# A two-layer block with an expert mixer on one core: the gates' one-hot products in the format of the other products

**Profile.** The page is one execution under the profiler, slowest core; times in us unless marked ns, Lnnn a source line. Parts: engine busy times, 40 slices in busy tenths (PEclk is TensorE's granted clock), DMA queues, the critical chain, the costliest instruction groups (busy, mean ns, idle before and its releaser), DMA issues.

```text
span 4327.2 us, 54714 instructions
## 1 busy us (share of the span) xinstructions
PE 4180.9 (97%) x19972; PEld 3472.2 (80%) x19972; DVE 1912.8 (44%) x3520; ACT 1328.1 (31%) x1663; POOL 1903.9 (44%) x1408
## 2 busy tenths in 40 slices
PE   8999989999999999999997999999999999999998
PEld 7888668888888767888776988777888888888887
DVE  3213543212220453220276553597798466653333
ACT  3222243223222233322332333333333322222222
POOL 4444334444444424444432535445323555555553
PEclk9999999999999999999898999999999999999999
DMA  3222112222222212222210003233455755543332
GB/s 136 97 97 90 59 69 96 95 101 88 97 97 97 81 59 78 97 97 97 82 61 20 1 21 108 98 132 131 139 192 199 249 193 194 194 155 127 116 126 78
DMA packets 130174, 469.65 MB, mean 109 GB/s; under 512 B 8320, under 2 KB 74112, under 8 KB 87552
## 3 DMA queue, kind: packets, MB, share of 16 engines
q1 hardware_dynamic: 49392, 351.29, 22.8%
q10 hardware_dynamic: 80656, 116.61, 7.9%
HBM read 409.15 MB, written 58.72 MB: 108 GB/s over the span
## 4 chain that ended last, share of the span: by engine, by line
issue 38%; PE 33%; POOL 23%; DVE 5%; DVEq 1%; ACT 0%; POOLq 0%; ACTq 0%
POOL w_lo L423 23%; PE bank L1075 9%; PE bank L1076 9%; PE bank L1077 9%; DVE hot L2642 1%; PE bank L1625 1%; PE bank L1643 1%; PE bank L1855 1%; PE bank L1639 1%; DVE hot L2645 1%; DVEq L2642 0%; DVE gk L2270 0%; DVE gv L2270 0%; DVE gq L2270 0%; DVE p_t L2294 0%
## 5 line engine op out<-in xcount | busy, mean ns | idle before, releaser
L423 POOL TENSOR_TENSOR w_lo<-raw,w_hi 128x512 fp32r<-128x512 f32 x1324 | 1803.9, 1393 | 2251.9 <-ACT w_hi L526 2251.8
L1075 PE MATMUL bank<-h_hi,w_hi 128*128 128x512 f32 x3232 | 1279.8, 396 | 37.5 <-POOL w_lo L423 20.8
L1077 PE MATMUL bank<-h_hi,w_lo 128*128 128x512 f32 x3232 | 1265.0, 391 | 0.0
L1076 PE MATMUL bank<-h_lo,w_hi 128*128 128x512 f32 x3232 | 1264.8, 391 | 0.0
L526 ACT ACTIVATE w_hi<-raw 128x2048 fp32r<-128x2048 f32 x331 | 632.4, 1911 | 1123.2 <-PE bank L1077 1097.8
L1075 PEld LDWEIGHTS bank<-h_hi,w_hi 128*128 128x128 f32 x3232 | 611.9, 189 | 172.0 <-issue 29.5
L1077 PEld LDWEIGHTS bank<-h_hi,w_lo 128*128 128x128 f32 x3232 | 610.8, 189 | 129.8
L1076 PEld LDWEIGHTS bank<-h_lo,w_hi 128*128 128x128 f32 x3232 | 611.8, 189 | 126.7 <-issue 1.7
L1075 PE MATMUL bank<-w_mix_hi,w_hi 128*128 128x512 f32 x1024 | 398.4, 389 | 0.9 <-ACT stage L885 0.9
L1077 PE MATMUL bank<-w_mix_hi,w_lo 128*128 128x512 f32 x1024 | 398.4, 389 | 0.0
L1076 PE MATMUL bank<-w_mix_lo,w_hi 128*128 128x512 f32 x1024 | 398.3, 389 | 0.0
(11 more groups left out here) (369 smaller groups left out, 4379.9 us busy)
## 6 DMA issues: line engine op xcount, KB each, us to landing
raw<-weights SPq DMA_DIRECT2D x331, 1024.0 KB, 4.8
g_store<-g_buf ACTq DMA_DIRECT2D x8, 4096.0 KB, 18.3
g_in<-g_store ACTq DMA_DIRECT2D x32, 1024.0 KB, 5.5
s_store<-stage ACTq DMA_DIRECT2D x44, 512.0 KB, 2.9
s_in<-s_store ACTq DMA_DIRECT2D x22, 1024.0 KB, 7.5
x<-x_in SPq DMA_DIRECT2D x4, 512.0 KB, 8.6
out<-x SPq DMA_DIRECT2D x8, 256.0 KB, 2.2
keys_sb<-keys ACTq DMA_DIRECT2D x1, 1024.0 KB, 4.7
```

Of the source, the lines that this page charges most:

```text
L423: pool.tensor_tensor(w_lo[:, slot, cols], raw[:, slot, cols], w_hi[:, slot, cols].bitcast(F32), ALU.subtract).then_inc(lo_written, 1)
L1075: pe.matmul(out_ap, w_hi[:, slot, cols], m_hi, start=start, stop=False)
L1076: pe.matmul(out_ap, w_hi[:, slot, cols], m_lo, start=False, stop=False)
L1077: return pe.matmul(out_ap, w_lo[:, slot, cols], m_hi, start=False, stop=stop)
```

**Timings so far.**

| | before |
|---|---|
| time, median of 3 runs | 4332.11 us |
| time of the profiled execution | 4329.36 us |
| its span | 4327.2 us |
| granted TensorE clock, mean | 0.982 |
| TensorE busy (matmuls) | 4180.9 us (97%) |
| VectorE busy | 1912.8 us (44%) |
| ScalarE busy | 1328.1 us (31%) |
| GpSimd busy | 1903.9 us (44%) |
| DMA rate over the span | 109 GB/s |

**Computes.**

```python
def _peer(h, w_q, sub_keys, u_tab, v_tab):
    ...
    scores = jnp.einsum("thpd,hpkd->thpk", qry, sub_keys.astype(jnp.float32))
    s_top, i_top = lax.top_k(scores, PEER_TOPK)
    ...
    best, pos = lax.top_k(cand, PEER_TOPK)
    idx = jnp.take_along_axis(cand_idx, pos, axis=-1)
    gate = jax.nn.softmax(best, axis=-1)
    ...
        u = u_tab[ib]
        act = jax.nn.gelu(jnp.einsum("td,thkd->thk", tb, u).astype(jnp.float32), approximate=False)
        vv = v_tab[ib]
        return jnp.einsum("thk,thkd->td", (gb * act).astype(vv.dtype), vv)
```

**Modification.** The one-hot matrices get the type F32R, and so does the gate in a high part; what the rounding leaves out (gate minus its high part) becomes a second matrix. Each token's gate matrix is now the sum of two F32R matmuls of 128x128 instead of one f32 matmul. VectorE writes three matrices per quad by four operations on 128x512 (two compares, two multiplies) with broadcast operands, instead of four operations on 128x128 and one on 128x512. One of them waits for the one before it. A chunk now holds four score tiles instead of two, so 32 score tiles run in the gate stage, 60 of the 64 tiles go ahead of time, and only the last two groups keep theirs. The loop of ScalarE over a chunk is unrolled.

```diff
@@ -61,8 +61,9 @@
 GROUPS = NKEYS // EG
 CHUNK = 64
 CHUNKS = TOKENS // CHUNK
-AHEAD = 22
+AHEAD = 30
 AHEAD_TILES = 2 * AHEAD
+assert AHEAD == GROUPS - 2
 CHOICE_TILES = 6
 QUAD_BUFS = 4
 QUADS = TOKENS // 4
...
@@ -256,7 +258,8 @@
 
 
         offset[0] = region
-        chosen = place("chosen", [P, 3, TOKENS], F32)
+        chosen = place("chosen", [P, 2, TOKENS], F32)
+        gate_hi = place("gate_hi", [P, TOKENS], F32R)
         numbers = place("numbers", [P, P], F32)
         stage = place("stage", [P, 2, 2, TOKENS], F32)
         kept = offset[0]
...
@@ -279,8 +282,12 @@
 
 
         offset[0] = kept
-        hot = place("hot", [P, QUAD_BUFS, 4, 2, P], F32)
+        hot_first = [place(f"hot_first{b}", [P, 4, P], F32R) for b in range(QUAD_BUFS)]
+        hot_hi = [place(f"hot_hi{b}", [P, 4, P], F32R) for b in range(QUAD_BUFS)]
         g_buf = place("g_buf", [P, 2, NKEYS, CHUNK], F32)
+        hot_lo = [place(f"hot_lo{b}", [P, 4, P], F32R, at=at)
+                  for b, at in enumerate((sq_at, sq_at + 4 * P * 4, tmp_at, region - 2 * TOKENS * 4))]
+        gate_lo = place("gate_lo", [P, TOKENS], F32, at=region - TOKENS * 4)
 
 
         offset[0] = kept
...
@@ -915,23 +922,20 @@
 
                 stored = [sem("gates_stored0"), sem("gates_stored1")]
                 for c in range(CHUNKS):
-                    for half in range(2):
-                        with act.Fori(0, CHUNK // 32) as i:
-                            c_ev.loop(i, 4)
-                            for b in range(4):
-                                q = CHUNK // 4 * c + CHUNK // 8 * half + b
-                                at = act.snap(i * 16 + (CHUNK // 2 * half + 4 * b))
-                                act.wait_ge(sem("quad_done"), i * 4 + (q + 1))
-
-                                if c >= 2:
-                                    act.wait_ge(stored[c % 2], 16 * (c // 2))
-                                else:
-                                    act.wait_ge(sem("late_landed"), 64 + 32)
-                                c_ev.up(act.activation(
-                                    g_buf[:, c % 2, :, bass.ds(at, 4)],
-                                    banks[quad_banks[b]][:, :].rearrange("p (t i) -> p i t", t=4), ACT.Copy))
-                        c_ev.end(CHUNK // 32)
-                        n = CHOICE_TILES * TT + 2 * c + half
+                    for quarter in range(4):
+                        for b in range(4):
+                            q = CHUNK // 4 * c + 4 * quarter + b
+                            at = 16 * quarter + 4 * b
+                            act.wait_ge(sem("quad_done"), q + 1)
+
+                            if c >= 2:
+                                act.wait_ge(stored[c % 2], 16 * (c // 2))
+                            else:
+                                act.wait_ge(sem("late_landed"), 64 + 32)
+                            c_ev.up(act.activation(
+                                g_buf[:, c % 2, :, at:at + 4],
+                                banks[quad_banks[b]][:, :].rearrange("p (t i) -> p i t", t=4), ACT.Copy))
+                        n = CHOICE_TILES * TT + 4 * c + quarter
                         stage_row(n, 0)
                         stage_row(n, 1)
                         store_tile(n)
...
@@ -1852,26 +1855,27 @@
                         at = q - QUAD_BUFS + 1
                         pe.wait_ge(sem("quad_stored"), at if i is None else i * PER_TRIP + at)
                     for n in range(4):
-                        ins = pe.matmul(banks[quad_banks[q % 4]][:, n * P:n * P + P], hot[:, q % 4, n, 1, :],
-                                        hot[:, q % 4, n, 0, :], start=True, stop=True)
+                        for second, part in enumerate((hot_hi, hot_lo)):
+                            ins = pe.matmul(banks[quad_banks[q % 4]][:, n * P:n * P + P], hot_first[q % 4][:, n, :],
+                                            part[q % 4][:, n, :], start=second == 0, stop=second == 1)
                     c_quad.up(ins)
 
                 PER_TRIP = CHUNK // 4
 
                 def chunk_quads(c, i=None):
 
-                    for half in range(2):
+                    for quarter in range(4):
                         for e in range(2):
-                            for n in range(4):
-                                quad(CHUNK // 4 * c + 8 * half + 4 * e + n, i)
+                            for n in range(2):
+                                quad(CHUNK // 4 * c + 4 * quarter + 2 * e + n, i)
                             for part in range(2):
-                                ahead_row(CHOICE_TILES * TT + 2 * c + half, e, part, i)
+                                ahead_row(CHOICE_TILES * TT + 4 * c + quarter, e, part, i, 4)
 
                 chunk_quads(0)
                 with pe.Fori(0, CHUNKS - 1) as i:
                     c_quad.loop(i, PER_TRIP)
-                    used.loop(i, 2)
-                    c_sa.loop(i, 2)
+                    used.loop(i, 4)
+                    c_sa.loop(i, 4)
                     chunk_quads(1, i)
                 for c in (c_quad, used, c_sa):
                     c.end(CHUNKS - 1)
...
@@ -1925,15 +1929,6 @@
                 v_products(AHEAD - 2)
                 s_products(AHEAD)
                 v_products(AHEAD - 1)
-                with pe.Fori(0, (GROUPS - AHEAD - 2) // 2) as i:
-                    used.loop(i, 8)
-                    c_s.loop(i, 4)
-                    c_v.loop(i, 12)
-                    for g in range(AHEAD, AHEAD + 2):
-                        s_products(g + 1, i)
-                        v_products(g, i)
-                for c in (used, c_s, c_v):
-                    c.end((GROUPS - AHEAD - 2) // 2)
                 s_products(GROUPS - 1)
                 v_products(GROUPS - 2)
                 v_products(GROUPS - 1)
...
@@ -2592,8 +2587,11 @@
 
                 def keep_chosen(t):
                     dve.wait_ge(sem("chosen_turned"), t + 1)
-                    c_cho.step(dve.tensor_copy(chosen[:, :, t * P:t * P + P],
-                                               banks[5][:, 0:3 * P].rearrange("p (a b) -> p a b", a=3)))
+                    at = slice(t * P, t * P + P)
+                    dve.tensor_copy(chosen[:, 0:2, at], banks[5][:, 0:2 * P].rearrange("p (a b) -> p a b", a=2))
+                    local.step(dve.tensor_copy(gate_hi[:, at], banks[5][:, 2 * P:3 * P]))
+                    c_cho.step(dve.tensor_tensor(gate_lo[:, at], banks[5][:, 2 * P:3 * P], gate_hi[:, at].bitcast(F32),
+                                                 ALU.subtract))
 
                 for t in range(TT):
                     dve.wait_ge(sem("key_scores_written"), 4 * t + 4)
...
@@ -2637,21 +2635,29 @@
                     if q >= QUAD_BUFS:
 
                         dve.wait_ge(sem("quad_done"), i * QUAD_BUFS + (q - QUAD_BUFS + 1))
-                    for n in range(4):
-                        at = slice(4 * q + n, 4 * q + n + 1) if i is None else bass.ds(dve.snap(i * (4 * QUAD_BUFS) + (4 * q + n)), 1)
-                        dve.tensor_scalar(hot[:, q % 4, n, 0, :], numbers[:, :], chosen[:, 0, at], chosen[:, 2, at],
-                                          ALU.is_equal, ALU.mult)
                     four = slice(4 * q, 4 * q + 4) if i is None else bass.ds(dve.snap(i * (4 * QUAD_BUFS) + 4 * q), 4)
-                    c_hot.up(dve.tensor_tensor(hot[:, q % 4, :, 1, :], numbers[:, None, :].to_broadcast([P, 4, P]),
-                                               chosen[:, 1, four, None].to_broadcast([P, 4, P]), ALU.is_equal))
+
+                    def over_keys(row):
+                        return row[:, four, None].to_broadcast([P, 4, P])
+
+                    first, hi, lo = hot_first[q % 4], hot_hi[q % 4], hot_lo[q % 4]
+                    every = numbers[:, None, :].to_broadcast([P, 4, P])
+                    local.up(dve.tensor_tensor(lo[:, :, :], every, over_keys(chosen[:, 0]), ALU.is_equal))
+                    dve.tensor_tensor(first[:, :, :], every, over_keys(chosen[:, 1]), ALU.is_equal)
+                    local.held()
+                    local.up(dve.tensor_tensor(hi[:, :, :], lo[:, :, :].bitcast(F32), over_keys(gate_hi[:, :].bitcast(F32)), ALU.mult))
+                    local.held()
+                    c_hot.up(dve.tensor_tensor(lo[:, :, :], lo[:, :, :].bitcast(F32), over_keys(gate_lo), ALU.mult))
 
                 for q in range(QUAD_BUFS):
                     hots(q)
                 with dve.Fori(0, QUADS // QUAD_BUFS - 1) as i:
                     c_hot.loop(i, QUAD_BUFS)
+                    local.loop(i, 2 * QUAD_BUFS)
                     for q in range(QUAD_BUFS, 2 * QUAD_BUFS):
                         hots(q, i)
-                c_hot.end(QUADS // QUAD_BUFS - 1)
+                for c in (c_hot, local):
+                    c.end(QUADS // QUAD_BUFS - 1)
 
 
                 chunked = lambda ap: ap.rearrange("p (c t) -> p c t", c=CHUNKS)
...
```

(13 more changed lines are left out.)

**Outcome.** About level: a run takes 0.21% less time than it did.

| | before | changed |
|---|---|---|
| median | 4331.56 us (13 runs, 4325.91 to 4333.6) | 4321.62 us (13 runs, 4317.93 to 4328.35) |
| ratio | 1 | 0.9979, 95% interval 0.997 to 0.9987 |
| span of the profiled execution | 4327.2 us | 4320.0 us |
| VectorE busy | 1912.8 us | 2080.2 us |
| TensorE records | 19972 | 19972 |

The changed kernel is 0.21% faster, about 10 us (5.6 to 13.0 by the interval).

What follows compares the result with a forecast made beforehand. The prediction took VectorE to bound the changed gate stage: 32 x 14.9 = 477 us plus some 15 us of TensorE waiting, 492 us against 473 us before, so +19 us, about 4352 us, range 4285 to 4445 us.

Steps and rivals of the forecast that it cites:

- VectorE bounds the new stage at 14.9 us per quarter: Gate stage: VectorE, at 14.4 to 15.4 us per quarter, sets the pace; 32 x 14.9 = 477 us.
- TensorE pays 15 us more for waiting: Gate stage: some 15 us added to 477 us because TensorE now waits for VectorE at the quads.
- operations 0.60 us apart: VectorE in a quarter: sixteen operations of 128x512, one following another 0.60 us later, so 9.6 us.
- 0.6 us for the dependent multiplies: VectorE in a quarter: about 0.6 us for the last multiply that waits on the one before it.
- 4.2 us lost to GpSimd per tile: Gate stage: GpSimd shuts VectorE out while writing w_lo, some 4.2 us per tile, 32 times after the change.
- 18.4 of the 18.66 us of a half chunk: Old gate stage: TensorE's own work, 10.9 us for the tile's products and about 7.5 us for the quads' half-products.
- The forecast's 473 us: Work before the change: sixteen half chunks, 299 us, plus sixteen further tiles in the last groups, 174 us.
- 18.4 us if it costs a whole f32 product: Slower rival, gate stage: narrow products at 0.234 us, TensorE 588 us, kernel about 4447 us; no chance of its own.
- The prediction's way to the faster side: Gate stage: broadcast operations don't collide with GpSimd, TensorE bounds at 12.7 to 13 us, about 4275 us; faster 0.31.

**Why the prediction was wrong.**

**Main cause of the measured outcome.** The kernel before worked in half chunks of one score tile and eight quads, and lost 0.62 us in each of 15 of them, 9.3 us in all, because TensorE waited for VectorE's one-hot matrices. The changed kernel works in quarters of one tile and four quads: there are 10.9 us of wide products for every four quads instead of every eight, so TensorE no longer runs out of quads. With that arrangement alone, in the old format, the kernel took 4321.31 us. With the old arrangement and less work for VectorE (one compare in place of four compare-and-multiply operations, so the gate is left out) it took 4321.33 us. The full change takes 4321.62 us, and gains in two places: its gate stage keeps only 3.9 of the 9.3 us, as the new format makes the start and the quarters longer, and 4.3 us are gained ahead of the stage. The new format and the broadcast operations, in the old arrangement, cost 101 us (4432.03 us).

**Failed step: VectorE bounds the new stage at 14.9 us per quarter, and TensorE pays 15 us more for waiting.** The parts of that term were close: operations 0.60 us apart, 0.6 us for the dependent multiplies, 4.2 us lost to GpSimd per tile, together 14.4 us at the least. The forecast took the middle of 14.4 to 15.4 us. With TensorE's low product taken away, so that VectorE alone sets the pace, a quarter took 14.53 us. That is 0.05 us less than TensorE's 14.58 us in the changed kernel, so neither holds the other up for long. The 15 us for waiting had no row behind it. The changed kernel shows two waits of TensorE, 8.5 us in all, both at the start of the stage, and none after it. A likely reason is that the four buffers of quads let VectorE's slow stretches and TensorE's quads lie at different times; no run varied the buffers. The new stage was forecast at 492 us and took 472.6 us. Of these 19 us, 32 x 0.32 = 10 us are the quarters, and 9 us the waiting, as the stage holds only 472.6 - 32 x 14.58 = 6 us beside its quarters. They are most of the 30 us between 4352 and 4321.62 us. The old stage, 476.5 us and not 473, and the 4.3 us ahead of the stage are most of the rest.

**Overlooked: the wait that was already there.** The prediction put 18.4 of the 18.66 us of a half chunk down to TensorE's own work, 10.9 us for the tile and 7.5 us for the quads. But half a chunk without a wait takes 2 x 9.02 = 18.04 us, and 0.62 us are waiting. The record showed it as an idle time of 0.31 us before TensorE's quads, released by VectorE. The forecast's 473 us contain it in every half chunk; the trace has it 15 times. With TensorE's own 14.6 us per quarter as the bound, the forecast's sum would have been 32 x 14.6 = 467 us against 473 us, a small gain, and that gain is this wait.

**Left open and now measured: the narrow product.** The prediction gave TensorE 14.6 us per quarter if a narrow product in the new format costs as much as an f32 half-product (0.117 us), 12.7 us if it costs a quarter of a wide one (0.057 us), and 18.4 us if it costs a whole f32 product (0.234 us). Measured are 0.111 us and 14.58 us, so the first holds. The other two are refuted: leaving out 512 of these products with their VectorE work took off 57.4 us, 0.112 us each.

**Right: the broadcast operations collide with GpSimd.** The prediction's way to the faster side said that they don't. They do: 1.77 us in place of 0.68 us while w_lo is written, 908 to 948 ns on average. The Trainium skill, page "SBUF — State Buffer", section "Who interferes with whom", says that a tensor_tensor with both inputs in SBUF contends with GpSimd's reads; the traces here agree. The mean of 692 ns of the one compare of before misled: while GpSimd ran, it was mostly the 128x128 operations around that compare that were held up (a group of four took 4.35 us in place of 1.11 us).

**The sum, and what stays open.** In the stage the removed waits give 15 x 0.62 = 9.3 us. Against that stand 64 x 0.05 = 3.2 us, as two quads and a row take 7.29 us with the new format and 7.24 us with the old, and 2.2 us at the start, where the first quad comes 5.0 us after the transposes instead of 2.8 us. That leaves 3.9 us, and the two traces show 3.9 us less.

With 4.3 us ahead of the stage and 0.7 us behind it that makes 8.9 us, and the medians differ by 9.9 us (5.6 to 13.0). The two profiled spans differ by 7.2 us only, as the changed one reached the first transposes of the picks 1.7 us later; why is open.

The 4.3 us ahead of the stage go with the new format and not with the arrangement, in eight traces, one of each kernel. From the third transposes of the picks to the fourth, the kernel before, the one with the new arrangement in the old format and the one with less work for VectorE take 72.1 us each; TensorE waits 3.49 us for GpSimd's w_lo, and the granted clock from 3000 to 3045 us averages 0.92. The changed kernel and the four others with the new format take 67.4 us each, with a wait of 1.5 us and a clock of 1.00. What delays w_lo is open. Just before, the change makes VectorE's one copy of the picks three operations, 0.98 us instead of 0.60 us, which shifts what VectorE does while GpSimd works; no run varied that alone.

In the stage alone, the old format with four tiles per chunk takes 466.1 us against 472.6 us of the full change, and it gives back 4.3 us ahead of it. That would make it 2 us faster; the medians, 4321.31 and 4321.62 us, don't separate the two. The old format with the shorter stretch ahead of the stage was not tried.

**What to carry to other kernels.**

Where two engines hand over in turn and both are nearly full, look for a short idle time that recurs in each period, and measure what it costs by the distance between two equal starts with and without it (here 9.64 and 9.02 us), as the recorded 0.31 us was half of the cost. More independent work per handover can remove it without making anything cheaper. Before a product is moved to another format, compare the distances between starts in both formats, and check what a second product of a split costs the engine that writes its operand. Compare the two traces ahead of the changed stage too: here about half of the gain of the full change lay there.

**What the runs showed of the hardware.**

- Narrow products in F32R with 128x128 weights started 0.111 us apart with 128 columns and with 64 alike, and so did the two halves of an f32 product with 128 columns; products with 512 columns start 0.226 us apart. The Trainium skill, page "TensorE: Matmul & The Clock Gate", section "LDWEIGHTS (loading the stationary operand)", has the time of a weight load grow with its columns, P / 1.2 ns, which is an estimate of 107 ns for 128; the measured 0.111 us fit that, though no run varied the weights.
- GpSimd's four pieces of w_lo and VectorE's operations on two SBUF inputs held each other up: VectorE lost 14.53 - 4 x 2.62 = 4.05 us per tile, and the four pieces took 6.84 us against 5.03 us while VectorE was idle, just ahead of the stage.
- Where TensorE idled in every half chunk (new format, two tiles), the mean granted clock of the stage was 0.83, so a part of it ran at 1.2 GHz instead of 2.4 GHz; TensorE had waited 50 times there, 60.8 us in all. VectorE set the pace and waited for TensorE only four times, 1.5 us in all, so this added little to the time.
- Ahead of the stage one wait of TensorE of 3.49 us went with a mean granted clock of 0.92 from 3000 to 3045 us, so a part of this time was spent at 1.2 GHz and not 2.4 GHz; where that wait was 1.46 us the clock was 1.00. The stretch took 72.1 and 67.4 us, so of the 4.7 us only 2.0 are the wait itself.
